# Where a hybrid layer sums its second gate vector and splits its first up matrix

### Which function is being tuned?

```python
def hybrid_layer(x, cond_act, cos, sin, w_ada, b_ada, w_in, b_in, w_pool, pool_scale, conv_w,
                 w_branch, w_o, ln1_g, ln1_b, w_up, b_up, w_down, ln2_g, ln2_b):
    ada = (cond_act @ w_ada + b_ada)[:, None, :]              # 1024 -> 6 x 1024
    sh1, sc1, g1, sh2, sc2, g2 = jnp.split(ada, 6, axis=-1)
    u = layer_norm(x) * (1 + sc1) + sh1
    proj = u @ w_in + b_in                                    # 1024 -> 2564 + 4 x 1024 gate logits
...
    gates = jax.nn.sigmoid(gate_logit)
    merged = None
    for n in range(N_BRANCH):
        term = gates[..., n * D_MODEL:(n + 1) * D_MODEL] * (branches[n] @ w_branch[n])
        merged = term if merged is None else merged + term
    mixed = merged @ w_o
    x = layer_norm(ALPHA * x + g1 * mixed) * ln1_g + ln1_b
    u2 = layer_norm(x) * (1 + sc2) + sh2
    hdn = jnp.square(jax.nn.relu(u2 @ w_up + b_up))           # 1024 -> 4096
    x = layer_norm(ALPHA * x + g2 * (hdn @ w_down)) * ln2_g + ln2_b
    return x
```

### What does the change do?

The chunks of vector 3 leave gate tiles five and six and go, with those of the next layer's vectors, between the perceptron's blocks: `MLP_CHUNKS` says how many `gemv` stand before block 0 and after each of blocks 0 to 6. The row sums of vector 3 go behind the products of `up3`, and two dummy products of 256 columns (`keep_busy`) take their place among the column sums. The raw first up matrix is loaded ahead of the slab `gate6` half 1, its high parts are made in gate tiles five and six, and so are its low parts, each whole. VectorE makes the low part of `o1` half 1 after the first half tile of the residual instead of ahead of it, and some operations around `x2T` change places. The work on values is otherwise the same.

```diff
@@ -184,12 +184,14 @@
         if g == 1:
             jobs += mod_jobs(LAYER_MODS, 0, lo)
     jobs += [(("o", h, t), lo) for h in range(2) for t in range(TC)]
-    jobs += mod_jobs(LAYER_MODS, 1, (6,)) + mod_jobs(LAYER_MODS, 2, (7,)) + mod_jobs(LAYER_MODS, 3, lo)
+    jobs += mod_jobs(LAYER_MODS, 1, (6,)) + mod_jobs(LAYER_MODS, 2, (7,))
     jobs += [(("x2T", t, b), (4 + 2 * t + b,)) for t in range(TC) for b in range(2)]
     jobs += [(("upt", t), (4 + t,)) for t in range(TC)]
     for j in range(9):
         if j < 8:
             jobs += [(("up", j, i), lo) for i in range(2)]
+        if j == 3:
+            jobs += mod_jobs(LAYER_MODS, 3, lo)
         if j == 1:
             jobs += [(("down", t, h), (4 + 2 * t + h,)) for t in range(TC) for h in range(2)]
         if j == 8 and not last:
@@ -198,7 +200,8 @@
 
 
 
-CHUNKS_BESIDE = (2, 2, 2, 2, 2, 2, 2)
+CHUNKS_BESIDE = (2, 2, 2, 2, 2, 0, 0)
+MLP_CHUNKS = (1, 2, 1, 2, 1, 2, 2, 1)
 
 
 def gate_jobs(j, group):
@@ -236,7 +239,7 @@
     "piece_high": (0, len(IN_PIECES)), "piece_low": (0, len(IN_PIECES)),
     "high_ready": (len(FIRST_SPLIT), len(SPLIT_SLABS)), "u_ready": (KD, 12),
     "affine": (2, 4), "squares": (2, 4), "var_ready": (9, 4), "root_ready": (11, 8), "ctx_squares": (1, 0), "tile_out": (0, 0), "conv_ready": (0, 1), "merged": (0, 12), "sel_ready": (0, 1), "hdn_ready": (0, 8),
-    "late_high": (0, 3), "late_low": (0, 3),
+    "late_high": (0, 3), "late_low": (0, 2),
 }
 
 
@@ -653,7 +656,7 @@
                 for name, h in LAYER_SLABS:
                     if l == 0 and (name, h) == ("in0", 0):
                         load_first_biases()
-                    if (name, h) == ("o1", 0):
+                    if (name, h) == ("gate6", 1):
                         b, n = sec.bank(("PV", 3), 1)
                         sp.wait_ge(free[b], n)
                         for part in range(2):
@@ -780,20 +783,15 @@
                 gated(3)
                 mod_chunks(sec, 2, 2, 3)
                 mod_start(sec, 3)
-                mod_chunks(sec, 3, 0)
-                gated(4)
-                mod_chunks(sec, 3, 1)
                 gated(5)
+                mod_chunks(sec, 3, 0, 1)
+                tile_roots(1, 1)
                 mod_chunks(sec, 3, 2, 3)
                 if sec.last:
-                    tile_roots(1, 1)
                     inverse_root(3, 0)
                     inverse_root(4, 1)
                 else:
-                    mod_chunks(sec, 4, 0, 1)
-                    tile_roots(1, 1)
-                    mod_start(sec, 4)
-                    mod_chunks(sec, 4, 2, 3)
+                    mod_part(sec, 4)
                     mod_part(sec, 5)
                     tile_roots(3, 3)
 
@@ -1584,21 +1582,14 @@
                 tokens_out_by_tile(both("o1"), [("o", 1, i) for i in range(TC)], ui)
                 def sums_of_second():
 
-                    rows = [start(("mod", 3, 0, h)) for h in range(2)]
                     idle = start(("x2T", 0, 0))
-                    for c in (1, 2, 3):
+                    for c in (1, 2):
                         slot, before = sec.chunk(c, 3)
                         pe.wait_ge(m_free[slot], before + 1)
 
-                    def row(h):
-                        ins = product(rows[h][:, :], ones, sums(sec, 3)[:, COLS * h:COLS * h + COLS],
-                                      start=True, stop=True)
-                        done(ins, ("mod", 3, 0, h))
-                        return ins
-
                     o = start(("mod", 1))
                     columns_of_sums(1, o, range(4))
-                    row(0)
+                    keep_busy(idle, 1)
                     ins = columns_of_sums(1, o, range(4, KD))
                     done(ins, ("mod", 1))
                     signal(ins, S["acc_used"])
@@ -1609,7 +1600,7 @@
                     ins = columns_of_sums(2, o, range(4, KD))
                     done(ins, ("mod", 2))
                     signal(ins, S["acc_used"])
-                    signal(row(1), S["acc_used"])
+                    keep_busy(idle, 1)
 
                 sums_of_second()
                 turn_tile(0, "x2T", TC)
@@ -1617,8 +1608,6 @@
                 def up_of_tile(o, tt, ks):
 
                     for k in ks:
-                        if k == 6:
-                            pe.wait_ge(S["late_low"], sec.at("late_low", 3))
                         if k % 4 == 0:
                             pe.wait_ge(S["u_ready"], sec.at("u_ready", 8 + 2 * tt + k // 4 + 1))
                         ins = multiply(o[:, :], ui(k, tt), cut(slab("up0", k // 4), k % 4, 0, COLS),
@@ -1655,6 +1644,8 @@
                     if 1 <= j < 8:
                         features_out(both(f"up{j}"), [("up", j, 0), ("up", j, 1)], u, N, 2,
                                      wait=finish_first if j == 1 else lambda k: None)
+                    if j == 3:
+                        reduce_part(3)
                     if j == 1:
                         downs = {(i, h): start(("down", i, h)) for i in range(TC) for h in range(2)}
                     if j == 8 and not sec.last:
@@ -2146,8 +2137,8 @@
                         high_part("o0", 0)
                         gate_tanh(7)
                         high_part("o0", 1)
-                        for h in range(2):
-                            high_late(h)
+                    if g in (5, 6):
+                        high_late(g - 5)
                     if g < 4:
                         for j in range(2):
                             o = ready(("PT", g, j))
@@ -2160,7 +2151,7 @@
                     act.wait_ge(b, 4 * l + 4)
                 load_norm(l, 1)
                 high_part("o1", 1)
-                high("up1")
+                high_part("up1", 0)
                 squares_of_tile(sec, 1, 0)
                 normal_tile(sec, 0, 2)
                 copied(("mod", 1))
@@ -2169,9 +2160,8 @@
                 squares_of_tile(sec, 2, 1)
                 normal_tile(sec, 1, 4)
                 modulate_block("x2T", 1, 1, mcol2)
+                high_part("up1", 1)
                 load_norm(l, 2)
-                copied(("o", 1, 1))
-                gate_rows(3, [grow1])
                 for tt in range(TC):
                     copy_out(("upt", tt), tanhg[:, tt, :], ready(("upt", tt))[:, :])
                 for j in range(8):
@@ -2193,6 +2183,9 @@
                         high(f"up{j + 1}")
                     if j == 7:
                         high_part("down7", 1)
+                    if j == 3:
+                        copied(("o", 1, 1))
+                        gate_rows(3, [grow1])
                     if j == 2 and not sec.last:
                         load_rows(l + 1)
                         load_biases(l + 1)
@@ -2845,6 +2838,12 @@
                                           term[:, i, :].rearrange("p (m n) -> p m n", m=2), ALU.add
                                           ).then_inc(S["merged"], 1)
 
+                def low_late(h):
+
+                    hi, lo = up_parts[h]
+                    dve.wait_ge(S["late_high"], sec.at("late_high", h + 1))
+                    dve.tensor_tensor(lo, up_raw[h], hi.bitcast(F32), ALU.subtract).then_inc(S["late_low"], 1)
+
                 chunk = 2
                 for g in range(8):
                     if g < 4:
@@ -2881,18 +2880,13 @@
                         for _ in range(CHUNKS_BESIDE[g]):
                             gemv(chunk // 4, chunk % 4)
                             chunk += 1
+                    if g in (5, 6):
+                        low_late(g - 5)
 
                 low("o0", 1)
                 for i in range(2, 4):
                     dve.wait_ge(S["merged"], sec.at("merged", 8 + i + 1))
                     split_u(i)
-                def low_late(h, c0, n):
-
-                    hi, lo = (v[:, c0:c0 + n] for v in up_parts[h])
-                    dve.wait_ge(S["late_high"], sec.at("late_high", h + 1))
-                    dve.tensor_tensor(lo, up_raw[h][:, c0:c0 + n], hi.bitcast(F32), ALU.subtract
-                                      ).then_inc(S["late_low"], 1)
-
                 def low_apart():
 
                     slot, _ = sec.slab(APART)
@@ -2901,9 +2895,6 @@
                                       ).then_inc(w_free[slot], 1)
 
                 low("o1", 0)
-                low_late(0, 0, WCOLS)
-                low_late(1, 0, WCOLS // 2)
-                low("o1", 1)
 
                 def halves_of_tile(job, i, h):
                     cols = slice(COLS * h, COLS * h + COLS)
@@ -2938,10 +2929,9 @@
                     scaled(1, m + 2, total[:, 1:2]).then_inc(S["affine"], 1)
                     for c in (1, 2):
                         copied(("mod", c))
+                    split_block("x2T", 0, 0)
                     modulate_block("x2T", 0, 1, mcol2)
-                    for b in range(2):
-                        split_block("x2T", 0, b)
-                    low_late(1, WCOLS // 2, WCOLS // 2)
+                    split_block("x2T", 0, 1)
```

(15 more changed lines are left out.)

### What did one profiled run look like?

One profiled execution on the slowest core, in us unless ns is written; L12 is line 12 of the kernel. 1 busy time (PEld: TensorE's weight loads), 2 busy tenths in 40 slices (PEclk: granted clock), 3 DMA queues, 4 the chain that ended last, 5 costly groups with the idle time before them and its releaser, 6 DMA issues.

```text
span 1310.8 us, 18809 instructions
## 1 busy us (share of the span) xinstructions
PE 1273.5 (97%) x7777; PEld 1055.1 (80%) x7777; DVE 932.3 (71%) x1230; ACT 522.2 (40%) x803; POOL 104.3 (8%) x152
## 2 busy tenths in 40 slices
PE   4999999999999999999999999999999999999997
PEld 2798756547976479989988899987998998889896
DVE  5867677658869665877898666676587789665547
ACT  3322235214357143554344434334344434443432
POOL 2200110100000110011002000001010100000000
PEclk9999999999999999999999999999999999999999
DMA  9643550326520584678873777546567795355551
GB/s 375 239 141 112 179 193 1 102 91 224 207 100 1 195 276 156 239 277 276 311 288 129 254 242 242 187 158 257 175 234 276 269 327 198 101 189 193 193 193 65
DMA packets 105055, 257.75 MB, mean 197 GB/s; under 512 B 8230, under 2 KB 11783, under 8 KB 104715
## 3 DMA queue, kind: packets, MB, share of 16 engines
q1 hardware_dynamic: 81016, 172.40, 38.5%
q0 software_dynamic: 20192, 75.58, 16.1%
q10 hardware_dynamic: 3762, 8.57, 1.9%
HBM read 255.49 MB, written 1.05 MB: 196 GB/s over the span
## 4 chain that ended last, share of the span: by engine, by line
PE 86%; DVE 7%; ACT 3%; DMA 3%; issue 1%; POOL 0%; DVEq 0%; ACTq 0%; POOLq 0%
PE bank L824 82%; PE bank L995 4%; DVE weights_low L2384 1%; DMA start_ring<-in_w_mod_dram 1%; ACT weights_high L1756 1%; ACT even_A L1890 1%; DMA even_yT<-in_w_mod_dram 1%; DVE even_A L2336 1%; DMA weight_ring<-in_o_w_in_dram 1%; DMA weight_ring<-in_w_in_dram 0%; DVE modulation_sums L2239 0%; DVE negated_maxima L2331 0%; DVE forget_of_keys L2821 0%; DVE odd_weights_low L2384 0%; ACT mergedT L2047 0%
## 5 line engine op out<-in xcount | busy, mean ns | idle before, releaser
L2384 DVE TENSOR_TENSOR weights_low<-weight_ring,weights_high 128x2048 fp32r<-128x2048 f32 (+2 forms) x118 | 259.3, 2200 | 195.2 <-ACT weights_high L1756 194.6
L1756 ACT ACTIVATE weights_high<-weight_ring 128x2048 fp32r<-128x2048 f32 (+2 forms) x118 | 217.6, 1844 | 309.2 <-PE bank L824 290.7
L824 PE MATMUL bank<-uT_high,weights_high 128*128 128x256 f32 (+1 forms) x1136 | 324.0, 285 | 0.2
L824 PE MATMUL bank<-uT_high,weights_low 128*128 128x256 f32 (+1 forms) x1136 | 321.3, 283 | 0.0
L824 PE MATMUL bank<-uT_low,weights_high 128*128 128x256 f32 (+1 forms) x1136 | 321.3, 283 | 0.0
L824 PEld LDWEIGHTS bank<-uT_high,weights_high 128*128 128x128 f32 (+1 forms) x1136 | 216.1, 190 | 2.9 <-issue 1.0
L824 PEld LDWEIGHTS bank<-uT_low,weights_high 128*128 128x128 f32 (+1 forms) x1136 | 216.2, 190 | 1.2
L824 PEld LDWEIGHTS bank<-uT_high,weights_low 128*128 128x128 f32 (+1 forms) x1136 | 216.2, 190 | 0.5
L2239 DVE SCALAR_TENSOR_TENSOR modulation_sums<-modulation_ring,silu_c_columns,modulation_sums 128x1024 f32<-128x1024 f32 x112 | 143.7, 1283 | 9.8 <-DMA modulation_ring<-in_w_mod_dram 6.2
L824 PE MATMUL bank<-weights_high,hidden_high 128*128 128x512 f32 x240 | 93.8, 391 | 0.0
L824 PE MATMUL bank<-weights_low,hidden_high 128*128 128x512 f32 x240 | 93.5, 390 | 0.0
(11 more groups left out here) (346 smaller groups left out, 2181.3 us busy)
## 6 DMA issues: line engine op xcount, KB each, us to landing
weight_ring<-in_w_in_dram SPq DMA_DIRECT2D x52, 1024.0 KB, 6.4
modulation_ring<-in_w_ada_dram POOLq DMA_DIRECT2D x48, 1024.0 KB, 6.3
weight_ring<-in_w_down_dram SPq DMA_DIRECT2D x32, 1024.0 KB, 4.9
weight_ring<-in_w_up_dram SPq DMA_DIRECT2D x28, 1024.0 KB, 5.1
modulation_ring<-in_w_mod_dram POOLq DMA_DIRECT2D x16, 1024.0 KB, 5.6
weight_ring<-in_o_w_in_dram SPq DMA_DIRECT2D x10, 1024.0 KB, 5.1
norm_rows<-in_w_branch_dram SPq DMA_DIRECT2D x16, 512.0 KB, 5.7
weight_ring<-in_w_o_dram SPq DMA_DIRECT2D x8, 1024.0 KB, 8.0
```

Of the source, the lines that this page charges most:

```text
L824: return track(pe.matmul(*args, **kw))
L1756: act.activation(ring[:, s, c0:kn * cols], wring[:, slot, c0:kn * cols], ACT.Copy).then_inc(S["high_ready"], 1)
L2384: dve.tensor_tensor(lo[:, s, c0:kn * cols], wring[:, slot, c0:kn * cols], hi[:, s, c0:kn * cols].bitcast(F32), ALU.subtract).then_inc(w_fr ...
```

### What were the times without the change?

| | before |
|---|---|
| median of 3 runs | 1314.47 us (1312.74 to 1314.53) |
| profiled execution | 1312.6 us, span 1310.8 us |
| TensorE busy | 1273.5 us (97%) |
| VectorE busy | 932.3 us (71%) |
| ScalarE busy | 522.2 us (40%) |
| GpSimd busy | 104.3 us (8%) |
| mean DMA rate | 197 GB/s |
| chain of work that ended last | 86% TensorE, 7% VectorE, 3% ScalarE, 3% DMA |
| mean granted clock | 0.997 |

### What happened to the run time?

Run time went up by 0.71%.

| | before | changed |
|---|---|---|
| median | 1313.61 us (1312.17 to 1316.06, 6 runs) | 1324.13 us (1321.31 to 1326.46, 6 runs) |
| profiled execution | 1312.6 us, span 1310.8 us | 1326.46 us, span 1324.6 us |
| TensorE busy | 1273.5 us | 1288.1 us |
| VectorE busy | 932.3 us | 932.3 us |
| mean granted clock, profiled execution | 0.997 | 0.989 |

The changed kernel is slower: ratio over all runs 1.0071, 95% interval 1.0057 to 1.0084 (the two medians alone give 1.0080). The profiled execution of it is also its slowest, so its trace holds somewhat more loss (13.8 us of span) than the medians (10.5 us).

A forecast was written before the change was run, and what follows sets the result against it. TensorE, busy for 97% of the span, was taken to bound the kernel; 1.9 (row sums) + 1.9 (stall) - 1.5 (gain) = 2.3 us a layer, 4.6 us for two, gave 1319.0 us, between 1313.6 and 1321.5.

The forecast's parts named there:

- The wait at block 0: Ahead of `down0`: two chunks after block 0 instead of one, 2.60 us each against 0.7 us slack; TensorE stalls about 1.9 us.
- What follows the wait: Products from `down0` on, behind the stall: no loss of clock was forecast, 0 us a layer.
- The row sums between the blocks: Two row sums of vector 3 placed between perceptron blocks that leave TensorE no slack: 1.9 us a layer more.
- The gain from `o1` to `up0`: From `o1` to `x2T`: 0.43 us wait gone, 0.84 us less for dummy products, new split order; 1.5 us a layer saved.
- The way to a time that is not slower: Norm's chain starts some 2 us sooner, shortening the stretch 3 us a layer; block 0's stall half as long; about 1314 us.
- The other double chunks just fit: Between perceptron blocks, double chunks other than the one after block 0 were to just fit, with no cost counted.
- Relief of VectorE in the gate tiles buys nothing: Gate tiles five and six: TensorE has no idle time there, so less VectorE work gains nothing by itself.

### Why the prediction had the direction right and half of the size

The prediction was slower by 4.6 us (1319.0, at most 1321.5); the median came out 10.5 us slower, at 1324.13 us, beyond the range.

**Main cause: two moves of like size, each with a fall of TensorE's clock from 2.4 to 1.2 GHz.** The first is a second `gemv` chunk (VectorE's product of 1 MB of `w_ada`) after perceptron block 0. VectorE multiplies two chunks (5.24 us) ahead of the low part of `down0` half 0. TensorE, which has no slack between the perceptron's blocks, waits 1.91 us for it in each hybrid layer, and in four of five traced cases its clock then fell and cost 1.7 us more: 3.73 and 3.77 us in the trace of the changed kernel. With one chunk there and two after block 1, wait and fall were gone and the kernel took 1320.28 us instead of 1324.13, 3.9 us less, after some 0.7 us a layer that the two chunks after block 1 cost. With one chunk moved from behind block 1 to behind block 0 in the kernel before, in one layer, it took 3.5 us more (ratio 1.0020, 1.0007 to 1.0033), and the trace showed the same wait and fall. The Trainium skill, TensorE: Matmul & The Clock Gate, section HAM oscillation, describes such a chain in another kernel: TensorE waits for data, its clock is halved, and the next work starts slow. The waits drawn there are 3 to 5 us long; here 1.91 us was enough, with 0.65 and 0.50 granted in the two windows behind it.

The second move is that of the row sums of vector 3 behind `up3`, with one dummy product in each of their old places. Alone in the kernel before it cost 6.2 us (ratio 1.0043, 1.0029 to 1.0057): the sums are pure loss between the blocks, and the clock fell where they had stood. By the medians the two moves, 3.9 and 6.2 us, are nearly all of the 10.5.

**The wait at block 0: right.** The slack of 0.7 us against a chunk of 2.60 us was read from the trace of the kernel before and gave 1.9 us; the start times moved by 2.07 us in both layers.

**What follows the wait: this step failed.** The forecast priced the wait at its own length and the products behind it at full clock, so the fall behind it stood at nothing. In the trace it cost 1.66 and 1.69 us, 3.35 us in all.

**The row sums between the blocks: right, a little too dear.** Forecast at 1.9 us a layer from their price among the column sums, they cost 1.51 and 1.73 us behind `up3`. There they are pure loss, since TensorE is never idle in that part of the kernel before.

**The gain from `o1` to `up0`: this step failed too, and for the same reason.** It was forecast at 1.5 us a layer, from a wait of 0.4 us that goes, 0.84 us less work for TensorE and an earlier split. The mechanism was there: where the clock stayed at 2.4 GHz, in the second hybrid layer of the kernel with one chunk after block 0 and two after block 1, the whole stretch was 1.86 us shorter than before. But in the changed kernel it was 0.02 us longer in the first layer and 0.32 us longer in the second, because the clock was at 1.2 GHz for some 7 us. That is 3.3 us less gain than forecast. What had been taken away were two products of `ones` with 128 x 512 of sums; one dummy product of 256 columns a place was left between column sums that stream one column each. TensorE counts as busy throughout, and yet the clock fell. The row sums moved alone, in the kernel before, brought the same falls. With two dummy products a place the mean granted clock went from 0.992 back to 0.995, that of before, in all three kernels that had it; how many microseconds that gives back the timed runs leave open (1.6 and 2.3 us by the medians, inside the uncertainty). The prediction priced the products in the stretch by their time alone, all at full clock, and never asked what they did for the clock. The way to a time that is not slower which it named, a stretch shorter by 3 us a layer and half the stall, did not come about: the stretch was shorter by 1.86 us at best, and the stall came whole.

**The other double chunks just fit: wrong by little.** After blocks 4 and 5 they cost 0.68 us each in the first hybrid layer. The one after block 2 costs nothing that can be told apart, as the row sums stand ahead of `down2`: they cost the same 1.51 us with that double chunk and, in the kernel before, without it.

**Relief of VectorE in the gate tiles buys nothing: right.** Across the gate tiles of the first hybrid layer no time was gained; TensorE had no wait there to lose. Removing 4 chunks from there took work from an engine that nobody waited for there, and put it where TensorE did wait.

The sum: 2.07 + 2.07 us of waiting at `down0`, 1.66 + 1.69 us at half clock behind it, 1.51 + 1.73 us of rows, 1.36 us of the smaller waits, 0.02 + 0.32 us from `o1` to `up1` make 12.4 us in the trace, where 4.6 were forecast. The median is 10.5 us, which fits a clock that does not fall in every execution. With the second chunk and the thin filling both undone, what is left is 4.6 us (ratio 1.0031, 1.0017 to 1.0045). That this equals the forecast is chance: the forecast had counted 3.8 us of waits that this kernel does not have, and a larger gain. How the rest of the 10.5 divides between the two clock falls is known only from traces of single executions; the intervals of the timed runs are too wide for it.

### What carries over to other kernels?

Where TensorE is the limit, look for the place on the other engines' programs with the most slack ahead of a product, and compare that slack (here 0.7 us) with the unit of work that is to be moved there (2.60 us); the average of busy time (VectorE 71%) does not tell it. A wait of TensorE should be priced with what its clock may lose behind it, here 1.9 us and up to 1.7 more. Before removing or thinning products that look like ballast in a stretch of tiny ones, read the granted clock of that stretch and judge from several executions, since one may be spared.

### What did the runs show of the hardware that had not been expected?

- The granted clock fell to 0.50 while the trace has TensorE busy without a gap, over 10 us after the last idle time that it shows: eight products of one column took 1.71 us instead of 0.95. The same section of the Trainium skill (TensorE: Matmul & The Clock Gate, HAM oscillation) lays the fall to gaps in which the engine is idle; the first of the two falls in this case had none that the profile shows (the ends of products are modelled in it, so short gaps between tiny products could be hidden). So here the measurement decides, and busy time in a profile is no promise of the full clock.
- The fall differs from execution to execution of the same program. The second hybrid layer's sums ran at 0.50 in the trace of a kernel whose program there was that of before, and at 1.00 in the trace of before. In the attention layers, which no edit touched, the clock fell near 382 us in three of the eight traces and cost 3.2 us in two of them. The Trainium skill, TensorE: Matmul & The Clock Gate, section What's actually happening, calls the number of slow products at a kernel's start run-variable; the traces here show the same of falls in the middle of a kernel.
- Behind a wait of 1.91 us the clock fell in four of five traced cases and stayed in one: 2.13 us lost in that one, 3.73 to 3.77 in the others. An idle gap of 1.37 us ahead of `up0` left it at 1.00 in the trace of before. What tells the one from the other stays open.
